# A ScalarE function set with both logarithm and exponential, loaded explicitly at attention stages and norms

### What does this kernel compute?

```python
def rmsnorm(x, g):                       # the norm of tokens and of heads alike
    return x * lax.rsqrt(jnp.mean(x * x, axis=-1, keepdims=True) + EPS) * g
...
for layer in range(2):
    x = x + 0.5 * swiglu_half(x, ffn1_norm[layer], ...)      # Silu
    h = rms_norm(x, mix_norm[layer])
    # layer 0: MLA (8 heads, q and k normed: 16 norms) and dilated attention (12 norm tiles)
    # layer 1: sliding window and block-sparse attention (12 norm tiles; Gelu in the compression,
    #          Sigmoid for the gates), softmax by Exp
    x = x + mixed @ w_out
    x = x + 0.5 * swiglu_half(x, ffn2_norm[layer], ...)      # Silu
```

### What does the change do?

A helper asks for the set that holds Ln and Exp. It is called ahead of the last loop of the expert stage, ahead of the last loop of feed-forwards 0, 1 and 2, and twice in the CD stage (after Gelu and after Sigmoid). Ahead of the Silu loop of each of the four feed-forwards the set with Silu is asked for. No activation, wait or matmul is changed.

```diff
--- before.py
+++ after.py
@@ -191,6 +191,10 @@
                     dve.wait_ge(s_hi, n + 1)
                     dve.e.tensor_tensor(lo[:, 0:w], raws[n % NRAW][:, 0:w], hi[:, 0:w].bitcast(F32),
                                         ALU.subtract).then_inc(s_lo, 1)
+
+        def act_log_exp(act):
+
+            act.e.preload_act_table_set("natural_log_exp_and_others")
 
         def pe_weight(pe):
             n = n_pe[0]
@@ -1390,6 +1394,7 @@
                     act.e.activation(CT[i % 8][0], H[(NE + i) % 4], ACTF.Copy).then_inc(s_ch, 1)
                 if g:
                     act_high(act, 4)
+            act_log_exp(act)
             for n in range(8):
                 act_high(act, 1 - n % 2)
                 act_gained(act, 3, 1, n, [fg1[:, k:k + 1] for k in range(KT)])
@@ -1659,6 +1664,7 @@
                 act_rms(act, 2, banks[7], rf2)
             else:
                 act_rms(act, u, banks[6], rff)
+            act.e.preload_act_table_set("silu_and_others")
             for i in range(FT):
                 if i > (f == 0):
                     act_high(act, 2)
@@ -1666,6 +1672,8 @@
                 act.e.activation(tmpf[i % 4], tmpf[i % 4], ACTF.Silu).then_inc(s_silu, 1)
                 act.wait_ge(s_glu, FT * f + i + 1)
                 act.e.activation(aR[i][0], tmpf[i % 4], ACTF.Copy).then_inc(s_ahi, 1)
+            if f < 3:
+                act_log_exp(act)
             for n in range(8):
                 act_high(act, 3)
                 if f < 3:
```

### What did one profiled run look like?

How to read it: one execution, slowest core, us unless ns; L and a number is a source line. 1 busy time by engine, 2 the same in 40 slices (tenths; PEclk the granted TensorE clock), 3 DMA queues, 4 the chain that set the end, 5 groups by cost and what they waited for, 6 DMA issues and landing times.

```text
span 5181.9 us, 57683 instructions
## 1 busy us (share of the span) xinstructions
PE 4800.7 (93%) x23136; PEld 3759.7 (73%) x23136; DVE 2650.1 (51%) x4869; ACT 2007.7 (39%) x2939; POOL 190.1 (4%) x354
## 2 busy tenths in 40 slices
PE   5998888999988999999999998887999999777999
PEld 3886666778877777788887884466888887534887
DVE  4556545347998666644445433424433433365442
ACT  4566444233346422232224325554323323644331
POOL 0000000000000011100000000000000000000000
PEclk8999999999999999999999999888999999756999
DMA  4112123323448755634442332021333333100332
GB/s 142 56 64 94 63 80 121 101 89 118 138 125 205 214 184 184 186 121 118 119 122 90 97 91 66 27 68 48 98 94 98 97 92 126 50 1 16 96 95 83
DMA packets 269658, 528.24 MB, mean 102 GB/s; under 512 B 149116, under 2 KB 149380, under 8 KB 268752
## 3 DMA queue, kind: packets, MB, share of 16 engines
q1 hardware_dynamic: 109872, 393.37, 24.6%
q0 software_dynamic: 28320, 97.63, 5.8%
q10 hardware_dynamic: 131200, 33.55, 3.0%
HBM read 465.96 MB, written 58.52 MB: 101 GB/s over the span
## 4 chain that ended last, share of the span: by engine, by line
PE 83%; DVE 8%; ACT 5%; issue 3%; DMA 1%; SPq 0%; POOL 0%; DVEq 0%; ACTq 0%; POOLq 0%
PE bank L202 25%; PE bank L204 25%; PE bank L203 25%; DVE arena L1926 1%; PE bank L1297 1%; PE bank L1836 1%; PE bank L1863 1%; ACT arena L1876 1%; DVE arena L1521 1%; PE bank L1848 1%; DVE r L192 1%; PE bank L728 1%; DMA gates_dram<-arena 0%; DVE arena L999 0%; PE bank L1752 0%
## 5 line engine op out<-in xcount | busy, mean ns | idle before, releaser
L202 PE MATMUL bank<-r,r 128*128 128x512 f32 (+2 forms) x5792 | 2275.4, 393 | 63.6 <-DVE r L279 25.5
L204 PE MATMUL bank<-r,r 128*128 128x512 f32 (+2 forms) x5792 | 2262.1, 391 | 0.0
L203 PE MATMUL bank<-r,r 128*128 128x512 f32 (+2 forms) x5792 | 2255.2, 389 | 0.0
L192 DVE TENSOR_TENSOR r<-arena,r 128x1024 fp32r<-128x1024 f32 (+2 forms) x751 | 902.8, 1207 | 1024.2 <-ACT r L182 1023.8
L202 PEld LDWEIGHTS bank<-r,r 128*128 128x128 f32 x5792 | 1099.8, 190 | 315.7 <-issue 52.5
L203 PEld LDWEIGHTS bank<-r,r 128*128 128x128 f32 x5792 | 1099.6, 190 | 240.0 <-issue 6.0
L182 ACT ACTIVATE r<-arena 128x1024 fp32r<-128x1024 f32 (+2 forms) x751 | 776.2, 1040 | 1268.1 <-PE bank L204 1219.8
L204 PEld LDWEIGHTS bank<-r,r 128*128 128x128 f32 x5792 | 1098.2, 190 | 232.1
L1537 DVE SCALAR_TENSOR_TENSOR arena<-bank,arena 128x512 f32<-128x512 f32 x256 | 188.5, 748 | 172.5 <-PE bank L204 172.2
L1848 PE MATMUL bank<-arena 128*128 128x128 f32 (+1 forms) x424 | 112.2, 379 | 121.8 <-DVE arena L1953 80.2
L1848 PEld LDWEIGHTS bank<-arena 128*128 128x128 f32 (+1 forms) x424 | 60.5, 178 | 188.5 <-DVE arena L1953 145.8
(11 more groups left out here) (312 smaller groups left out, 3479.8 us busy)
## 6 DMA issues: line engine op xcount, KB each, us to landing
arena<-in_pu_dram SPq DMA_DIRECT2D x128, 512.0 KB, 3.7
arena<-in_pv_dram SPq DMA_DIRECT2D x128, 512.0 KB, 3.7
arena<-in_wf_dram SPq DMA_DIRECT2D x64, 512.0 KB, 3.7
gates_dram<-arena ACTq DMA_DIRECT2D x8, 4096.0 KB, 24.2
arena<-gates_dram POOLq DMA_DIRECT2D x128, 256.0 KB, 3.0
arena<-in_ada_w_dram SPq DMA_DIRECT2D x48, 512.0 KB, 4.5
arena<-in_f1g_dram SPq DMA_DIRECT2D x44, 512.0 KB, 3.6
arena<-in_f1u_dram SPq DMA_DIRECT2D x44, 512.0 KB, 3.6
```

Source lines behind the costliest of these rows:

```text
L192: dve.e.tensor_tensor(lo[:, 0:w], raws[n % NRAW][:, 0:w], hi[:, 0:w].bitcast(F32), ALU.subtract).then_inc(s_lo, 1)
L202: pe.e.matmul(o, l[0], r[0], start=start, stop=False)
L203: pe.e.matmul(o, l[0], r[1], start=False, stop=False)
L204: return pe.e.matmul(o, l[1], r[0], start=False, stop=stop)
```

### How long did it take before?

| what | value |
|---|---|
| time, median of 3 runs | 5182.38 us (5178.26 to 5186.74) |
| profiled execution | 5183.75 us, span 5181.9 us |
| TensorE matmul busy | 4800.7 us, 93% of the span |
| VectorE / ScalarE busy | 2650.1 us (51%) / 2007.7 us (39%) |
| chain that ended last | PE 83%, DVE 8%, ACT 5%, issue 3%, DMA 1% |
| table loads at L1763 and L1766 (head norms) | 40 + 40, 51.3 us each group, 1283 ns one |
| table loads at L261 and L263 (token norms) | 8 + 8, 10.3 us each group |
| 16 MLA norms, 3200 to 3280 us | PE busy 66.39, ACT busy 71.33 of 80.00 us |

### What did the forecast say?

TensorE was taken to bound nearly the whole kernel, so only loads holding it up count: 15 + 1.3 + 5.1 + 2.6 + 2.6 = 26.6 us less, forecast 5156 us, range 5145 to 5169.

### What happened to the run time?

| | before | after |
|---|---|---|
| median of 4 runs each | 5183.25 us | 5152.55 us |
| lowest to highest | 5178.26 to 5186.74 | 5150.55 to 5154.82 |
| profiled execution (span) | 5183.75 (5181.9) | 5153.59 (5151.8) |

The account below looks back on a forecast made before the run.

Parts of the forecast that it names:

- MLA norms: 16 norms of attention stage AB: period from 4.42 us to about 3.5 us, about 15 us, plus 1.3 us for the last Exp load.
- four pairs of matmuls at 0.86 us: In one MLA norm period TensorE needs 3.44 us, and becomes the limit at about 3.5 us.
- mostly hidden: In the MLA norms the Ln load runs while TensorE sums the squares; the Exp load is not hidden.
- Dilated norms: 12 norms: loads inside the series bring nothing; two exposed loads at its end give 2.6 us.
- CD norms: 12 norms: loads inside the series bring nothing; four exposed loads at its end give 5.1 us.
- Token norms ahead of the two attention stages: Ahead of stages AB and CD: each shows one Exp load, 2.6 us together.
- Token norms in the feed-forwards: Two tiles of matmuls cover the norm, so the loads there bring 0.
- a few us: TensorE's granted clock could add or take this much where its idle gaps shrink; not in the sum.
- The forecast rival: Automatic loads ignore the request, all old ones stay, ten are added: about 5188 us; chance 0.03 for slower, 0.04 for same.

### Why was the prediction right, and by which terms?

The forecast was 5156 us (5145 to 5169), the measured median 5152.55 us: 26.6 us less by the forecast's sum, 30.7 us less by the medians. The main cause is the load of a function set between Ln and Exp in the 16 MLA norms of attention stage AB. ScalarE's chain of square, sum, Ln, load, Exp paced that series at 4.42 us a norm; without the load TensorE paces it at 3.65 us. From the first MLA projection to the last copy of MLA's values the time went from 82.5 to 65.4 us, 17.0 of the 30.1 us between the profiled spans. With 16 loads put back between Ln and Exp the kernel took 5166.14 us; with 16 loads put back ahead of Ln instead, timed beside it, it took 5152.1 us, 14.0 us less, and that stretch was 79.1 us in the one and 65.6 us in the other. The loads are alike; the place decides. The Trainium skill, page "ScalarE: Activation LUTs", section "Table sets: the hidden batching unit", says that one load of this set serves ln and then exp; the trace agrees: none of the 80 loads at the head norms is left. Its section "What ACT_TABLE_LOAD costs" gives 1283 ns plus a drain of some 1380 ns for a switch. The trace has the 1283 ns, and from the end of Ln to the start of Exp 1.32 us before and 0.04 us after: 1.28 us for the switch, with no drain beside it in this chain.

Point by point:

- MLA norms, forecast 15 us for the pace plus 1.3 us for the last one, measured 17.0 us. The reason was right, the terms were not. The forecast took TensorE's period as four pairs of matmuls at 0.86 us, about 3.5 us; it is 3.65 us on average, because in every second norm the two narrow projections start 1.00 and 0.97 us apart. From the first sum to the last the series went from 66.2 to 53.7 us, 12.5 us less: 1.3 us in its first step, where the Exp load was exposed as well, and 11.2 us in the 14 steps behind it. With the Exp load of the last norm the loads account for 13.8 us and not for 16.3. What made up for it was TensorE's clock, which the forecast didn't count here. Before the change it fell at the end of the series, to 0.50 from 3268 to 3274 us: the last norm's sum and its rotary matmul took 1.8 us longer, and the value matmuls behind them 1.5 us, 3.3 us in all. That this part came back is luck in the sum.
- The Ln load was called mostly hidden. It is: with only the Exp load put back the period is 4.29 us, so the Ln load had 0.13 us of the 0.77 us.
- Dilated norms, forecast 2.6 us at their end. The chain of waits from the last but one sum to the first value matmul went from 10.6 to 8.0 us, as forecast; by the first copy of the values 1.8 us were left, and in the kernel with only the call that serves the AB stage it was 4.6 us. This spread isn't that of the loads, which are the same there in both: part of it is the last sum, whose two matmuls took 2.08 us in the changed kernel and 1.43 us in the other.
- CD norms, forecast 5.1 us for four loads at their end, measured 5.7 us. From the last full sum but one to the value matmuls the chain became 5.0 us shorter (13.1 to 8.1). The number is met in part by luck: one of the four loads ran while TensorE made the last sum, which now stands in the chain with 0.65 us, so the loads gave 4.5 us; the other 0.6 us came from the sum before it, 2.09 us before and 1.48 us after.
- Token norms ahead of the two attention stages, forecast 2.6 us, measured 0.9 us at AB and 0.9 us up to CD's. Each lost one Exp load of 1.28 us, but at AB the sum matmuls ran at little more than half the pace in the changed kernel (3.39 us for four against 2.00 before) and took back 1.4 us; the matmuls up to the next wait then took 1.0 us less (12.1 against 13.1 us). In three kernels that differ from the changed one in other loads only, and in which these sums ran at the full pace, the stretch took 43.6 to 43.9 us, against 45.2 us in the changed kernel and 46.1 us before. At CD the chain from the sum to the first normed tile went from 6.13 to 4.85 us, 1.28 us as forecast. The four loads at the norms of MLA's latents, which the forecast left out, were worth nothing: from the latent matmuls to the first head projection it took 23.04 us before and after.
- Token norms in the feed-forwards, forecast 0, measured 1.3 us at feed-forward 0. This is the step that was wrong, that two tiles of matmuls cover the norm: there two norms follow each other, the second one's sum waits for x scaled by the first, and TensorE has to wait for it in spite of the matmuls at hand. Without the request ahead of it that stretch takes 368.25 us against 366.92. In the other feed-forwards, with one norm each, nothing shows that could be told from the spread.
- TensorE's granted clock was left as "a few us" in either direction. Some stretches in which it differs (us of the stretch, busy of PE, PEld, DVE, ACT and POOL, PEclk, DMA share, GB/s), before and then after the change, with the MLA norms, the value matmuls behind them and the first projections behind CD's token norm:

```profile
3197.50:3274.00 76.50, 62.89 (x128) 17.25 (x128) 39.29 (x60) 70.50 (x81) 0.00 (x0) 0.96 0.00 0
3274.00:3281.00 7.00, 6.31 (x12) 2.55 (x11) 2.92 (x5) 2.39 (x4) 0.00 (x0) 0.72 0.00 0
4348.00:4361.00 13.00, 13.00 (x48) 10.45 (x47) 9.07 (x14) 4.94 (x8) 0.00 (x0) 0.80 0.97 382
```

```profile
3195.70:3257.00 61.30, 58.69 (x128) 17.21 (x128) 38.85 (x59) 29.43 (x49) 0.00 (x0) 1.00 0.00 0
3257.00:3262.00 5.00, 4.31 (x12) 1.74 (x11) 3.28 (x6) 2.39 (x4) 0.00 (x0) 1.00 0.00 0
4326.00:4338.00 12.00, 12.00 (x46) 9.82 (x47) 9.31 (x14) 4.74 (x7) 1.00 (x2) 0.86 0.95 370
```

1.00 is 2.4 GHz and 0.50 is 1.2 GHz all the time. Before the change TensorE had idle time ahead of each sum. The clock was 1.00 all the same up to 3262 us, so the pace of 4.42 us is not a matter of the clock; it fell only at the end, where TensorE had no projections left (3.05 us busy of the 6 us up to 3268, then 0.50). After the change it is 1.00 through the norms and the value matmuls, and falls behind them (0.61 from 3262 to 3275 us). The fall at the end of the norms goes with the load between Ln and Exp: in the two kernels that have it (before, and the changed one with 16 of these loads put back) the slowest of the value matmuls took 1.06 us, in the four that don't 0.59 us. The start of CD, from its token norm to the compressed keys and values, got 1.9 us shorter, with 0.80 becoming 0.86: it took 26.1 to 26.3 us in the four kernels without loads in that token norm and 28.1 us in the two with them. The Trainium skill, page "TensorE: Matmul & The Clock Gate", section "Part 1: The HAM clock gate (the "warmup" mystery)", calls the low rate the default that activity lifts; these rows agree in direction (58.69 us busy of 61.30 at clock 1.00, 62.89 of 76.50 at 0.96). The AB sums show the other side: the granted clock was 0.72 there after the change (3150 to 3156 us) and 1.00 before it (3151 to 3157 us).

The loads that left the chain explain about 25 us: 1.3 (feed-forward 0) + 1.3 (AB token norm) + 13.8 (MLA) + 2.6 (dilated) + 1.3 (CD token norm) + 4.5 (CD norms) = 24.8 us. The other 5.3 us of the profiled span lie mostly where the granted clock differs: 3.3 us at the end of MLA, 1.9 us at the start of CD, 0.6 us in the CD norms, less 0.4 us at the AB token norm. The first two go with the loads in the traces of all six kernels measured (before, after and four variants), but no run changed the clock or the idle time without the loads, so this cause is read from the traces and not isolated. The rest is within the spread: the stretch ahead of the dilated values moves by 2.8 us between kernels whose loads there are the same, and the CD norms by 1.6 us. So the forecast's sum for the loads, 26.6 us, was 1.8 us too large, with one term of nothing that was 1.3 us; that the total stands only 4.1 us from the measured one owes something to errors that went opposite ways.

The forecast rival, that the automatic loads stay beside the explicit ones, didn't come true: 93 fewer loads were executed, where it would have been ten more.

### What carries over to other kernels?

Count function set loads by place, not by number: a load is worth its 1.28 us where the engine has just made the input of the next function itself (Ln, then Exp), and nothing where it runs while another engine is at work. Of 119 us of loads taken away, about 25 us were in the time; another 5 us came with them, mostly where TensorE's granted clock differs. When a load leaves a loop, work out the period of the next engine from the real starts of its instructions, narrow ones included: here 3.65 us and not the 3.44 us of four equal pairs.

### What did the runs show of the hardware?

- A load of a set that is already there isn't skipped by the chip: each of the 16 put back took its 1.28 us on ScalarE.
- The same sum matmuls (128 x 128 by 512, fp32) took 2.0 us or 3.4 us for four at the same place of two kernels that differ in no instruction near them. The stretch up to the first dilated values took 163.1 us in two kernels and 165.6 to 166.0 us in three whose loads there are the same.
- At the end of the MLA norms TensorE's granted clock was low in both kernels with the load between Ln and Exp and whole in the four without it: the slowest value matmul took 1.06 us and 0.59 us.
